# Reordering the opening of a decoder layer: V jobs as the tiles arrive, then K, Q, tanh and linear jobs

**Profile.** One profiled execution on the slowest core, in us unless ns is written; L12 is line 12 of the kernel. 1 busy time (PEld: TensorE's weight loads), 2 busy tenths in 40 slices (PEclk: granted clock), 3 DMA queues, 4 the chain that ended last, 5 costly groups with the idle time before them and its releaser, 6 DMA issues.

```text
span 1084.5 us, 17679 instructions; the slowest of 8 cores (1078.7 to 1084.5 us)
## 1 busy us (share of the span) xinstructions
PE 1025.4 (95%) x5362; PEld 494.2 (46%) x5362; DVE 613.9 (57%) x966; ACT 529.8 (49%) x705; POOL 142.4 (13%) x189
## 2 busy tenths in 40 slices
PE   3989999999999999999889999999999999999995
PEld 2444545454544454774334444444444444444442
DVE  2765455434431246677945656565656565656587
ACT  5544356576766768778983432222222222222143
POOL 1111033002300102531421210000000000000022
PEclk9989999999999999999999999999999999999997
DMA  8988254234412215523397933131313131312034
GB/s 269 308 233 242 86 136 123 85 98 113 127 50 55 64 35 128 143 67 116 100 275 183 217 92 113 35 117 40 117 39 117 40 117 39 117 40 78 1 136 175
DMA packets 74986, 126.42 MB, mean 117 GB/s; under 512 B 24048, under 2 KB 41072, under 8 KB 74352
## 3 DMA queue, kind: packets, MB, share of 16 engines
q1 hardware_dynamic: 57712, 121.05, 37.0%
q10 hardware_dynamic: 17184, 4.25, 2.4%
HBM read 103.65 MB, written 17.37 MB: 112 GB/s over the span
## 4 chain that ended last, share of the span: by engine, by line
PE 81%; DMA 5%; ACT 4%; DVE 4%; issue 4%; POOL 1%; ACTq 0%; SPq 0%; DVEq 0%; POOLq 0%
PE ps_JB L749 19%; PE ps_SA L768 19%; PE ps_SA L590 10%; PE ps_JB L651 10%; PE ps_OB L613 7%; PE ps_JB L646 4%; PE ps_SA L732 3%; ACT sb_BIG L867 2%; PE ps_JB L613 2%; DMA sb_BIG<-sb_BIG 2%; PE ps_SA L651 1%; DMA sb_BIG<-x_loc 1%; PE ps_TB L624 1%; DVE sb_BIG L1306 1%; PE ps_SA L646 1%
## 5 line engine op out<-in xcount | busy, mean ns | idle before, releaser
L867 ACT ACTIVATE sb_BIG<-ps_SA 128x1024 bf16<-128x1024 f32 (+1 forms) x288 | 278.3, 998 | 71.2 <-PE ps_SA L590 52.2
L768 PE MATMUL ps_SA<-sb_BIG 128*128 128x512 bf16 x1024 | 229.2, 381 | 3.7 <-DVE sb_BIG L1254 2.1
L749 PE MATMUL ps_JB<-sb_BIG 128*128 128x512 bf16 x1024 | 226.9, 379 | 1.0 <-ACT sb_BIG L912 1.0
L912 ACT ACTIVATE sb_BIG<-ps_JB 128x512 f32<-128x512 f32 x128 | 76.1, 596 | 293.0 <-PE ps_JB L749 289.5
L1306 DVE TENSOR_TENSOR sb_BIG<-ps_SA,sb_BIG 128x1024 f32<-128x1024 f32 x128 | 156.5, 1223 | 54.3 <-PE ps_SA L768 54.0
L590 PE MATMUL ps_SA<-sb_BIG 80*128 80x512 bf16 (+3 forms) x640 | 174.4, 353 | 12.7 <-ACT sb_BIG L867 11.0
L768 PEld LDWEIGHTS ps_SA<-sb_BIG 128*128 128x128 bf16 x1024 | 97.4, 98 | 129.9 <-issue 24.9
L749 PEld LDWEIGHTS ps_JB<-sb_BIG 128*128 128x128 bf16 x1024 | 100.0, 98 | 122.3 <-issue 1.9
L1254 DVE TENSOR_TENSOR sb_BIG<-sb_BIG 128x512 bf16<-128x512 f32 x128 | 88.3, 691 | 115.3 <-ACT sb_BIG L912 115.3
L613 PE MATMUL ps_OB<-sb_BIG 128*128 128x512 bf16 (+3 forms) x512 | 133.0, 350 | 3.5 <-DVE sb_BIG L1206 3.2
L651 PE MATMUL ps_JB<-sb_BIG 128*128 128x512 bf16 x544 | 133.7, 378 | 2.6 <-DVE sb_BIG L1168 2.6
(11 more groups left out here) (134 smaller groups left out, 944.6 us busy)
## 6 DMA issues: line engine op xcount, KB each, us to landing
sb_BIG<-w_m SPq DMA_DIRECT2D x32, 1024.0 KB, 5.9
sb_BIG<-x_loc SPq DMA_DIRECT2D x48, 512.0 KB, 6.1
sb_BIG<-w_in SPq DMA_DIRECT2D x10, 1024.0 KB, 14.2
y<-sb_BIG SPq DMA_DIRECT2D x15, 512.0 KB, 2.7
sb_BIG<-r_scratch SPq DMA_DIRECT2D x16, 256.0 KB, 4.4
sb_BIG<-k_scratch SPq DMA_DIRECT2D x8, 512.0 KB, 5.5
sb_BIG<-wtap SPq DMA_DIRECT2D x8, 512.0 KB, 5.1
sb_BIG<-w_out SPq DMA_DIRECT2D x8, 512.0 KB, 6.3
```

The lines of the kernel that those rows point to most:

```text
L749: ins = pe.matmul(JB[ft % 2][:], lhsT=W1B[fb % 2][:, k, ft * 128:(ft + 1) * 128], rhs=HN[:, k, 512 * tc:512 * (tc + 1)], start=(k == 0), s ...
L768: ins = pe.matmul(SA[ti % 2][:, half * 512:(half + 1) * 512], lhsT=FF[:, ii % 2, ft, 128 * ti:128 * (ti + 1)], rhs=W2B[:, fb % 2, ft, half ...
L867: a_exp.on(act.activation(out=PTb[:, wi % 3, 0:w], in_=SA[wi % 2][:, 0:w], func=AF.Exp, scale=0.125))
L912: a_rl.on(act.activation(out=rl[:, ft % 2, :], in_=JB[ft % 2][:], func=AF.Relu))
```

**Starting point.**

| what | value |
|---|---|
| median of 3 runs | 1092.01 us (1089.91 to 1126.23) |
| span of the profiled execution, slowest core | 1084.5 us |
| time of the profiled execution as a whole | not recorded apart from its span |
| the other cores' spans | 1078.7 to 1083.8 us |
| busy share TensorE / VectorE / ScalarE / GpSimd | 95% / 57% / 49% / 13% |
| first transpose, first projection, first score matmul | 10.70, 18.77, 86.65 us |
| TensorE busy from 0 to 130 us | 105.5 us |
| DMA engines' busy share, 15 to 50 us | 0.92 to 1.01 |

**Task.**

```python
xn = rms_norm(h, g_mix_norm[l])
proj = xn @ w_in[l]                          # 1024 -> 2560 columns
q, k, v, u = jnp.split(proj, [512, 1024, 1536], axis=-1)
q, k = partial_rope(to_heads(q)), partial_rope(to_heads(k))
attn = moba_attention(q, k, to_heads(v))     # causal, blocks of 256, top 3 blocks per query by q . mean(k)
a, gte = jnp.split(u + b_glu, 2, axis=-1)
conv = swish(layer_norm(depthwise_conv31(a * jax.nn.sigmoid(gte))))
h = h + jnp.concatenate([attn, conv], axis=-1) @ w_out[l]
h = h + jnp.square(jax.nn.relu(rms_norm(h, g_mlp_norm[l]) @ w_mlp_in[l])) @ w_mlp_out[l]
return rms_norm(h, g_final)
```

**Patch.** The opening's list is written anew. Loads: x tiles 0 and 1, the V weights, x tiles 2 to 7, then the K weights, the Q weights and the g weights, with the tables of cosines between them; the a weights follow once their staging buffers are free. Jobs: V of both pieces tile by tile, K of both, four Q, four g, four a (before, g and a alternated, and K of piece 0 came before V of piece 1). The first eight transposes are all evacuated by VectorE (before, ScalarE had every second one), number 8 moves to ScalarE. Since four tanh jobs now run ahead of the linear ones, their results get four buffers (sgs). ScalarE's first activation reads a constant of GpSimd instead of the loaded identity matrix. The last two opening jobs use banks S2 and S3 in place of S0 and S1. The diff:

```diff
--- before.py
+++ after.py
@@ -193,6 +193,7 @@
         t2 = cv.get([128, 512], F32)
         kb = cv.get([128, 2, 4, 512], BF16)
         sg = cv.get([128, 512], F32)
+        sgs = [sg] + [un[:, i, :] for i in range(3)]
         hTb = cv.get([128, 2, 512], BF16)
         hTt = cv.get([128, 2, 512], BF16)
 
@@ -310,9 +311,10 @@
             po, pn = 2 * c, 2 * c + 1
             kinds = {"Ko": [(po, "K", i) for i in range(4)], "Kn": [(pn, "K", i) for i in range(4)],
                      "Vo": [(po, "V", i) for i in range(4)], "Vn": [(pn, "V", i) for i in range(4)],
-                     "Q": [(pn, "Q", i) for i in range(4)], "G": [(pn, k, i) for i in range(4) for k in "ga"]}
+                     "Q": [(pn, "Q", i) for i in range(4)], "G": [(pn, k, i) for i in range(4) for k in "ga"],
+                     "g": [(pn, "g", i) for i in range(4)], "a": [(pn, "a", i) for i in range(4)]}
             if c == 0:
-                parts = [kinds[k] for k in ("Vo", "Ko", "Vn", "Kn", "Q", "G")]
+                parts = [kinds[k] for k in ("Vo", "Vn", "Ko", "Kn", "Q", "g", "a")]
             else:
                 parts = [kinds["Ko"], kinds["Vo"][:2], kinds["Kn"], kinds["Q"], kinds["Vo"][2:], kinds["Vn"], kinds["G"]]
             JOBS += [job for part in parts for job in part]
@@ -391,30 +393,27 @@
             return ("jp", "job")[n], job_no[(p, k, i)]
 
 
-        slots.append((None, [
-            ("ldx", 0), ("ldx", 1), ("sq", 0), ("sc", 0), ("ldx", 2), ("tr", 0), ("sc", 1), ("sq", 1), ("sq", 2), ("sq", 3), ("tr", 1),
-            ("cw", 0, 0), ("sc", 2), ("cw", 0, 1), ("sc", 3), job_half(0, 0, "V", 0), ("tr", 2), ("ldx", 3), ("sq", 4), ("ldw", 0, 0),
-            job_half(1, 0, "V", 0), ("tr", 3), job_half(0, 0, "V", 1), ("ldw", 0, 1), ("ldx", 4), job_half(1, 0, "V", 1), ("ldw", 1, 0),
-            ("cw", 1, 0), job_half(0, 0, "V", 2), job_half(1, 0, "V", 2), job_half(0, 0, "V", 3), ("cw", 1, 1), job_half(1, 0, "V", 3),
-            ("sc", 4), job_half(0, 0, "K", 0), job_half(1, 0, "K", 0), ("sq", 5), ("ldw", 1, 1), ("sq", 6), ("cs", 0), ("tr", 4),
-            job_half(0, 0, "K", 1), ("sq", 7), ("ldx", 5), ("sc", 5), job_half(1, 0, "K", 1), ("sc", 6), job_half(0, 0, "K", 2),
-            ("ldx", 6), job_half(1, 0, "K", 2), ("ldx", 8), job_half(0, 0, "K", 3), ("tr", 5), ("sc", 7), job_half(1, 0, "K", 3),
-            job_half(0, 1, "V", 0), ("ldx", 7), ("cs", 1), ("sq", 8), ("ldx", 9), ("tr", 6), ("ldw", 2, 0), ("tab",),
-            job_half(1, 1, "V", 0), ("sc", 8), ("hv",), job_half(0, 1, "V", 1), job_half(1, 1, "V", 1), ("ldw", 2, 1), ("sq", 9),
-            job_half(0, 1, "V", 2), ("tr", 7), job_half(1, 1, "V", 2), ("sc", 9), job_half(0, 1, "V", 3), job_half(1, 1, "V", 3),
-            ("cw", 2, 0), ("ldw", 3, 0), job_half(0, 1, "K", 0), ("kw", 0), job_half(1, 1, "K", 0), ("ldw", 3, 1), job_half(0, 1, "K", 1),
-            ("ldw", 4, 0), job_half(1, 1, "K", 1), job_half(0, 1, "K", 2), ("ldw", 4, 1), job_half(1, 1, "K", 2), job_half(0, 1, "K", 3),
-            ("ldx", 10), ("cw", 2, 1), ("kw", 1), ("ldx", 11), job_half(1, 1, "K", 3), ("tr", 8), ("cw", 3, 0), job_half(0, 1, "Q", 0),
-            ("kw", 2), ("ka", 0), ("ka", 1), ("cs", 2), job_half(1, 1, "Q", 0), job_half(0, 1, "Q", 1), job_half(1, 1, "Q", 1),
-            job_half(0, 1, "Q", 2), ("km", 0), ("cw", 3, 1), job_half(1, 1, "Q", 2), ("oh",), ("bw", 0), ("qr", 0), job_half(0, 1, "Q", 3),
-            job_half(1, 1, "Q", 3), ("cw", 4, 0), ("tr", 9), ("gate", 0), ("mx", 0, 0), ("sq", 10), ("hw", 0), ("hw", 1), ("br", 0),
-            job_half(0, 1, "g", 0), ("mx", 0, 1), ("cw", 4, 1), job_half(1, 1, "g", 0), ("mx", 0, 2), job_half(0, 1, "a", 0),
-            ("sq", 11), ("mx", 0, 3), ("ldx", 12), ("sel", 0), ("sc", 10), job_half(1, 1, "a", 0), ("hw", 2), ("von", 0),
-            job_half(0, 1, "g", 1), ("ldx", 13), job_half(1, 1, "g", 1), job_half(0, 1, "a", 1), ("bt", 0), ("sc", 11), job_half(1, 1, "a", 1),
-            ("tr", 10), job_half(0, 1, "g", 2), job_half(1, 1, "g", 2), job_half(0, 1, "a", 2),
-            job_half(1, 1, "a", 2), ("tr", 11), job_half(0, 1, "g", 3), job_half(1, 1, "g", 3), job_half(0, 1, "a", 3),
-            job_half(1, 1, "a", 3), ("hw", 3), ("ldx", 14), ("cs", 3), ("ldx", 15), ("ldx", 16),
-        ]))
+        def whole(p, k, i):
+            return [job_half(0, p, k, i), job_half(1, p, k, i)]
+
+        opening = [("ldx", 0), ("ldx", 1), ("ldw", 0, 0), ("ldw", 0, 1)] + [("ldx", j) for j in range(2, 8)]
+        opening += [("ldw", 1, 0), ("ldw", 1, 1), ("cs", 0), ("ldw", 2, 0), ("ldw", 2, 1), ("cs", 1), ("tab",), ("ldw", 3, 0), ("ldw", 3, 1),
+                    ("ldx", 8), ("oh",)]
+        opening += [("sq", 0), ("sc", 0), ("sq", 1), ("tr", 0), ("sc", 1), ("tr", 1), ("cw", 0, 0), job_half(0, 0, "V", 0), ("cw", 0, 1),
+                    ("sq", 2), ("sc", 2), job_half(1, 0, "V", 0), ("sq", 3)]
+        opening += whole(0, "V", 1) + [("tr", 2), ("sc", 3), ("sq", 4)] + whole(0, "V", 2) + [("tr", 3), ("sc", 4), ("sq", 5), ("tr", 4)]
+        opening += whole(0, "V", 3) + [("sc", 5), ("sq", 6), ("tr", 5)] + whole(1, "V", 0) + [("sc", 6), ("sq", 7), ("tr", 6)]
+        opening += whole(1, "V", 1) + [("sc", 7), ("hv",), ("tr", 7)] + whole(1, "V", 2) + [("cw", 1, 0)] + whole(1, "V", 3)
+        opening += [("von", 0), ("cw", 1, 1)] + [x for i in range(4) for x in whole(0, "K", i)] + [("kw", 0), ("cw", 2, 0)]
+        opening += whole(1, "K", 0) + [("cw", 2, 1), ("ldw", 4, 0), ("ldw", 4, 1), ("ldx", 9), ("ldx", 10), ("sq", 8)] + whole(1, "K", 1)
+        opening += [("cw", 3, 0)] + whole(1, "K", 2) + whole(1, "K", 3) + [("kw", 1), ("ldx", 11), ("km", 0)] + whole(1, "Q", 0)
+        opening += [("cs", 2)] + whole(1, "Q", 1) + [("cw", 3, 1)] + whole(1, "Q", 2) + whole(1, "Q", 3) + [("cw", 4, 0)] + whole(1, "g", 0)
+        opening += [("kw", 2), ("ka", 0), ("ka", 1), ("qr", 0), ("gate", 0), ("cw", 4, 1), ("sc", 8), ("mx", 0, 0), ("sq", 9)] + whole(1, "g", 1)
+        opening += [("mx", 0, 1), ("tr", 8), ("mx", 0, 2), ("sq", 10)] + whole(1, "g", 2) + [("mx", 0, 3), ("sel", 0)] + whole(1, "g", 3)
+        opening += [("sq", 11), ("sc", 9)] + whole(1, "a", 0) + [("bt", 0), ("bw", 0), ("br", 0), ("hw", 0), ("sc", 10), ("tr", 9)]
+        opening += whole(1, "a", 1) + [("hw", 1), ("sc", 11), ("tr", 10)] + whole(1, "a", 2) + [("tr", 11), ("hw", 2), ("ldx", 12)]
+        opening += whole(1, "a", 3) + [("hw", 3), ("ldx", 13), ("ldx", 14), ("cs", 3), ("ldx", 15), ("ldx", 16)]
+        slots.append((None, opening))
 
         slots.append((None, [job_half(n, 2, "K", i) for i in range(2) for n in range(2)]))
         A_SLOTS = len(slots)
@@ -499,13 +498,14 @@
                 _, k, i = JOBS[item[1]]
                 return "a" if k in "Vg" or (k == "Q" and i > 0) else "v"
             if kind == "tr":
-                return "a" if item[1] < 8 and item[1] % 2 == 0 or 9 <= item[1] < 12 else "v"
+                return "a" if 8 <= item[1] < 12 else "v"
             return "v"
 
         bank_of, read_no, free_by = {}, {}, {}
         n_read = {"a": 0, "v": 0}
         held = {}
         n_job = 0
+        open_bank = [("J0", "J1", "S0", "S1", "S2", "S3")[n % 6] for n in range(26)] + ["S2", "S3"]
         for si, (wi, items) in enumerate(slots):
             if wi is not None and wi < 2:
                 free_by[("qk", wi)] = [held[b] for b in ("S%d" % (2 * wi), "S%d" % (2 * wi + 1)) if b in held]
@@ -514,7 +514,7 @@
             for item in items:
                 kind = item[0]
                 if kind == "jp":
-                    b = ("J0", "J1", "S0", "S1", "S2", "S3")[n_job % 6] if si < A_SLOTS - 1 else ("J0", "J1")[n_job % 2]
+                    b = open_bank[n_job] if si < A_SLOTS - 1 else ("J0", "J1")[n_job % 2]
                     n_job += 1
                 elif kind == "tr":
                     b = ("T", "O")[item[1] % 2] if si < A_SLOTS else "T"
@@ -825,10 +825,9 @@
                         a_ev.on(act.activation(out=kb[:, slot, idx, :], in_=b, func=AF.Copy))
                     elif jk == "g":
                         act.wait_ge(v_half.h, 2)
-                        n = glu_no[(p, "a", idx)]
-                        if n >= 1:
+                        if p > 1:
                             wait_read(act, ("job", [J_ for J_ in range(J) if JOBS[J_][1] == "a"][-1]))
-                        a_ev.on(act.activation(out=sg, in_=b, func=AF.Tanh, bias=bg_half[:, idx:idx + 1], scale=0.5))
+                        a_ev.on(act.activation(out=sgs[idx if p == 1 else 0], in_=b, func=AF.Tanh, bias=bg_half[:, idx:idx + 1], scale=0.5))
                     elif jk == "h":
                         wait_read(act, ("job", J - 1))
                         a_hg.on(act.activation(out=sg[:, 0:256], in_=b[:, 256:512], func=AF.Tanh, bias=bg_half[:, idx:idx + 1], scale=0.5))
@@ -856,8 +855,8 @@
             d_ident.on(act.dma_start(out=ident[:], in_=ident_d), 16)
             d_vecs.on(act.dma_start(out=vecs[:], in_=vecs_d), 16)
 
```

(11 more changed lines are left out.)

**Estimate beforehand.** TensorE was taken to bound the opening only in part, the attention behind it at 95%. Gains of 3.2 and 7.2 us make at most 10.4 us; 7 to 8 us kept gives 1092 to about 1084 us, range 1077 to 1092 us.

**Effect.** Slower: a run takes 0.74% more time than it did.

The changed kernel took 1095.04 us (median of 9 runs; before 1088.66 us, median of 9). The ratio is 1.0074 with a 95% interval of 1.0062 to 1.0085: slower by about 8 us, where 8 us less was forecast. Ratios here leave out runs in which one die was disturbed; the medians of some experiments (1105.64 us, for instance) contain such runs, so only the ratios are compared.

A forecast was written before the change was run, and what follows sets the result against it.

The forecast's parts named there:

- the first projection starts 3.2 us earlier: Start of the opening: V weights move ahead of two x tiles, 1.05 MB or 3.2 us, so start near 15.5 us.
- V jobs run tile by tile: Opening, V jobs: run tile by tile, their matmuls cover the loads of the K weights; no separate size given.
- The term of 7.2 us: Between first projection and first score matmul: idle times of 3.66 and 1.01 us and 2.5 us of lower clock go.
- up to 10.4 us earlier: First score matmul: 7.2 us and 3.2 us together, the most that can be won, giving a start near 76 us.
- the opening's gain mostly survives: Attention behind the opening: TensorE-bound at 95% over the span, so the gain mostly lasts to the end, about 1084 us.
- The prediction's case for a slower kernel: Opening and next x tiles: two stops eat 10.4 us and 2 us more, a 3 us late start gives 1097 us.

The follow-up runs named there:

- all three moves: Changed kernel with two GLU stores ahead of the bias read back, x tile 12 and 13 loads ahead, squares one V job earlier; ratio to before 1.0013.

**Why the prediction was wrong.**

The prediction forecast 1084 us, 8 us less than before, with 1077 to 1092 us as its range; measured were 1095.04 us, 0.74% or 8 us more than before.

The main cause is an order in the list of loads and stores at the end of the opening, for which the prediction had no term. The rewritten list puts the first two stores of GLU results behind the read back of the selection bias, where the kernel before issued them in the gap between write and read. The engine that issues transfers works in order and waits 3.1 us for the write to land. So the first store is issued 3.9 us behind the write (81.83 and 77.89 us), and 0.43 us behind it where the stores were put ahead again. VectorE's third GLU transposition needs the first store's buffer; it waited for it before the change too, but started 2.1 to 4.9 us ahead of the first score matmul, and 0.1 to 1.9 us ahead of it in the changed kernel. Behind it stand the PSUM bank of the fourth linear job, which the second group of score matmuls needs, the third and fourth store, and the loads of x tiles 12 and 13, which now follow those stores in the list. With stores and loads put back in time, and the rest of the change kept, the kernel took 1.0028 times the time of before instead of 1.0074: 5.0 of the 8 us. With only the stores put back it was 1.0044. With only the loads put back it was 1.0068, because the loads then ran ahead of the first store, and VectorE waited up to 9.48 us for it.

The other 3 us are, by the landmarks, the opening itself. With stores and loads put back, the first score matmul still came at 88.1 us, against 84.8 us before, and the stretch behind it took as long as before.

The Trainium skill, "DMA: Bandwidth & Descriptors", section "Anatomy of one DMA", says that DMA engines do not wait on semaphores and that a wait is served on the issuing sequencer before dispatch. By that rule a wait holds all that stands behind it in the list, and the trace agrees: the stores' issue follows the read back's by 0.42 us.

The steps of the prediction, one by one. Times are medians over the eight cores of one execution of each kernel, where nothing else is said.

- That the first projection starts 3.2 us earlier was right: 3.4 us (18.2 to 14.8 us).
- That V jobs run tile by tile and the matmuls so cover the loads of the next weights missed what holds the V jobs themselves. From first projection to gate (the matmuls that rate the blocks) it took 51.2 us instead of 41.8 us. The V jobs ran in a loop of latencies through ScalarE, GpSimd and VectorE, with idle times of 0.94, 1.71, 1.67 and 1.15 us, while the x tiles lay ready. With the squares of later tiles one job earlier, the last two went and the gate came 2.7 us earlier; whether this helps the time once stores and loads are in order is not shown (1.0013 against 1.0028, with intervals that overlap), though the median core ended 2.2 us earlier. On six cores twelve of the first V matmuls also waited 0.76 to 1.67 us for the second half of their weights and took 4.35 to 5.28 us, against 3.19 us on the slowest core; why is not known. And about 1 us is work that moved, one job more and two transposes fewer ahead of the gate. The other idle times were not tried.
- The term of 7.2 us for waits and clock in the second half of the opening was mis-sized. It was read on the latest core, with a clock of 0.82 to 0.83 between 60 and 80 us; the median core reached its first score matmul 1.9 us earlier than that one. Those waits did go, but the time from gate to first score matmul fell by 2.6 us only, from 24.8 to 22.2 us: one job fewer and two transposes more stand in that stretch, and on the slowest core transposes there wait 0.78, 1.11 and 0.32 us.
- So the first score matmul, which was to come up to 10.4 us earlier, came 3.4 us later (84.8 to 88.2 us): there was no gain of the opening that could survive.
- That the opening's gain mostly survives, with nothing lost behind it, was wrong as well. It rested on TensorE's busy share of 95% over the whole span. The 15 us behind the first score matmul, up to the transpose of x tile 15, are not like that average: they took 20.6 us. From there on both kernels took about the same, 981.8 and 983.0 us.
- The prediction's case for a slower kernel named late x tiles and a stretch at the lower clock, and priced the late start at 3 us. It was right in kind, but lay outside the stated range, and the stretch lost 5.6 us. It laid the lateness to the tiles being loaded last, and not to the stores ahead of them, which wait for the read back and for VectorE.

What stays open: of the 8 us, all three moves leave 0.13%, 1.4 us, which the interval doesn't tell from nothing. VectorE's evacuations of the first transposes, the four tanh buffers and the moved banks were not undone one by one. Behind the first score matmul they cost nothing, as the stretch is back at 14.4 to 15.0 us with all of them in place; what they cost before it was not measured.

**What to carry to other kernels.**

Where several engines walk one list, read a reordering once for each engine, the DMA-issuing one above all: for every transfer, ask which wait now stands ahead of it, and who waits for its buffer. A gap between a write to memory and its read back is the place for stores that are ready. And where the slowest of eight cores is the time, one cause of three may be taken away with little to show for it: the median core's landmarks, over several executions, tell whether it was real.

**What the runs showed of the hardware.**

- One store of 128 KB took 4.36 us in the chain. With two x loads of 512 KB issued just ahead of it, 0.94 us before, it was issued at 86.86 us and VectorE, which needed its buffer, went on at 93.34 us, 6.5 us later. The Trainium skill, "DMA: Bandwidth & Descriptors", section "Anatomy of one DMA", fits about 2.0 us plus the bytes over 436 GB/s, which gives an estimate of 2.3 us; that fit is for transfers issued by GpSimd, and in these traces, with other transfers running, it took two to three times as long.
- After 3.65 us of idle time behind a busy stretch, the granted clock between 87 and 110 us was 0.85 on average, and 0.50 between 100 and 104 us, which is the lower of its two levels (1.2 of 2.4 GHz). Eight transposes took 1.06 us instead of 0.61 us. From the transpose of tile 12 to that of tile 15 it took 12.2 us (96.93 to 109.12 us), and 8.5 us in the kernel before on core 5 (92.55 to 101.05 us), where TensorE's idle time ahead of tile 12 was 0.55 us.
- In the profile of the kernel with the x loads moved alone, cores ran the same program with spans of 1083.2 to 1093.0 us, where their first score matmuls lay within 3.7 us of each other. The core that was last at its first score matmul (90.56 us, after 2.13 us of waiting for the bias's read back) also ended last; why its transfers landed later is not shown.
